# Attention value products split into two column halves of the TensorE array

**Trace summary.** One profiled execution on the slowest core, in us unless ns is written; L12 is line 12 of the kernel. 1 busy time (PEld: TensorE's weight loads), 2 busy tenths in 40 slices (PEclk: granted clock), 3 DMA queues, 4 the chain that ended last, 5 costly groups with the idle time before them and its releaser, 6 DMA issues.

```text
span 956.7 us, 13407 instructions
## 1 busy us (share of the span) xinstructions
PE 949.9 (99%) x4660; PEld 801.3 (84%) x4660; DVE 765.0 (80%) x1464; ACT 490.1 (51%) x800; POOL 118.3 (12%) x128
## 2 busy tenths in 40 slices
PE   9999999999999999999999999999999999999997
PEld 7888888899888888888888888888789888888886
DVE  6789888769578888887898878877678588888884
ACT  7535343688464453445635353465567455443432
POOL 1200000155620000000200000012161420000000
PEclk9999999999999999999999999999999999999999
DMA  9975666242755657477084747516950436665621
GB/s 351 322 243 198 198 210 234 66 144 89 246 194 176 227 171 254 139 240 237 29 291 161 252 153 241 220 48 212 319 174 2 154 110 230 209 227 168 211 96 45
DMA packets 122290, 179.20 MB, mean 187 GB/s; under 512 B 3040, under 2 KB 97400, under 8 KB 121988
## 3 DMA queue, kind: packets, MB, share of 16 engines
q1 hardware_dynamic: 114740, 168.20, 52.2%
q10 hardware_dynamic: 7200, 9.31, 2.9%
q0 software_dynamic: 304, 1.09, 0.4%
HBM read 177.49 MB, written 1.09 MB: 187 GB/s over the span
## 4 chain that ended last, share of the span: by engine, by line
PE 98%; issue 1%; DMA 0%; POOL 0%; ACT 0%; DVE 0%; DVEq 0%; POOLq 0%
PE ps L1346 94%; PE ps L1608 1%; PE ps L1387 1%; PE ps L1360 1%; PE ps L1805 0%; DMA lead<-in_first 0%; PE ps L1769 0%; PE ps L1472 0%; DVE x L1961 0%; DVEq L193 0%; POOLq L193 0%; POOL rstd L920 0%; PE ps L1818 0%; ACT ps L1015 0%; PE ps L1509 0%
## 5 line engine op out<-in xcount | busy, mean ns | idle before, releaser
L1346 PE MATMUL ps<-w_hi,xt_hi 128*128 128x512 f32 (+4 forms) x914 | 351.5, 388 | 0.4 <-ACT w_hi L990 0.4
L1346 PE MATMUL ps<-w_hi,xt_lo 128*128 128x512 f32 (+3 forms) x912 | 348.7, 385 | 0.0
L1346 PE MATMUL ps<-w_lo,xt_hi 128*128 128x512 f32 (+3 forms) x912 | 348.6, 385 | 0.0
L1907 DVE TENSOR_TENSOR w_lo<-raw,w_hi 128x2048 fp32r<-128x2048 f32 (+3 forms) x103 | 225.6, 2229 | 44.7 <-ACT w_hi L953 44.3
L2007 DVE STREAM_TRANSPOSE ps<-h 32x128 f32<-32x128 f32 x624 | 201.4, 323 | 9.2
L1346 PEld LDWEIGHTS ps<-w_hi,xt_hi 128*128 128x128 f32 x914 | 171.3, 188 | 33.9 <-issue 1.4
L1346 PEld LDWEIGHTS ps<-w_hi,xt_lo 128*128 128x128 f32 x912 | 171.1, 188 | 33.3
L1346 PEld LDWEIGHTS ps<-w_lo,xt_hi 128*128 128x128 f32 x912 | 171.1, 188 | 32.7 <-DVE w_lo L1921 0.4
L953 ACT ACTIVATE w_hi<-raw 128x2048 fp32r<-128x2048 f32 (+3 forms) x106 | 192.5, 1863 | 1.3 <-DMA raw<-in_l_ffn_wu 0.8
L1068 ACT ACTIVATE ht_hi<-ps 128x512 fp32r<-128x512 f32 x40 | 24.0, 599 | 285.1 <-DVE ps L2007 284.4
L1346 PE MATMUL ps<-down_hi,ht_hi 128*128 128x512 f32 x320 | 124.9, 390 | 0.0
(11 more groups left out here) (230 smaller groups left out, 816.7 us busy)
## 6 DMA issues: line engine op xcount, KB each, us to landing
raw<-in_l_ffn_wg SPq DMA_DIRECT2D x41, 1024.0 KB, 7.3
raw<-in_l_ffn_wu SPq DMA_DIRECT2D x41, 1024.0 KB, 9.8
raw_down<-in_l_ffn_wd SPq DMA_DIRECT2D x40, 1024.0 KB, 5.0
raw<-in_l_w_in SPq DMA_DIRECT2D x10, 1024.0 KB, 8.8
raw<-in_l_w_out SPq DMA_DIRECT2D x8, 1024.0 KB, 7.0
xn<-in_l_ffn_wd SPq DMA_DIRECT2D x4, 1024.0 KB, 7.8
raw<-in_l_w_in SPq DMA_DIRECT2D x4, 768.0 KB, 6.1
lead<-in_first SPq DMA_DIRECT2D x7, 384.0 KB, 6.2
```

The lines of the kernel that those rows point to most:

```text
L1346: return pe.matmul(dst, lhs, rhs, start=start, stop=stop, skip_group_check=True)
L1907: dve.tensor_tensor(part(w_lo), part(raw), part(w_hi).bitcast(F32), ALU.subtract).then_inc(main_lo, 1)
```

**Starting point.**

| what | value |
|---|---|
| time, median of 3 runs | 958.83 us (958.75 to 959.16) |
| the profiled execution's own time | 958.41 us |
| its span | 956.7 us |
| PE busy | 949.9 us (99%) |
| PEld busy | 801.3 us (84%) |
| DVE busy | 765.0 us (80%) |
| ACT busy | 490.1 us (51%) |
| granted TensorE clock | 0.998 of full speed |

**Computes.**

```python
# layer 0
o_a = band_attention(qa, ka, va, A_WINDOW, rel_bias, sinks)      # "swa"
o_b = causal_block_attention(q, k, kv[..., MLA_NOPE:])           # "mla"
o = jnp.concatenate([o_a, o_b], axis=-1) @ w_out
# layer 1
o_slc = nsa_selected(qc, ks, vs, sel_idx, c_cols)                # "slc"
o_win = band_attention(qc, kw, vw, NSA_WINDOW, c_cols)           # "win"
o_d = moba_attention(qd, kd, vd, rel_bias)                       # "moba"
# in each of them, per head:
p = softmax(q @ k.T * scale + bias)
o = p @ v                                                        # the value product
```

**Change tried.** Each value product over 128 queries becomes two over 64 queries each. The first is placed on columns 0 to 63 of the array and writes PSUM partitions 0 to 63, the second on columns 64 to 127, and writes partitions 64 to 127. Both stream the same 64 columns of values. The order of scores, turns and values in the loop stays.

```diff
+PART = P // 2
...
                         for kt in range(t + 1):
-                            ins = mm(ps[:, HEAD_BANK[name, t], hh * HEAD:(hh + 1) * HEAD],
-                                     turned_probs[:, kt * P:(kt + 1) * P], parts[name][3](kt, hh), kt == 0, kt == t)
+                            for at in range(0, P, PART):
+                                ins = pe.matmul(ps[at:at + PART, HEAD_BANK[name, t], hh * HEAD:(hh + 1) * HEAD],
+                                                turned_probs[:, kt * P + at:kt * P + at + PART], parts[name][3](kt, hh),
+                                                start=kt == 0, stop=kt == t, skip_group_check=True, tile_position=(0, at))
                     ins.then_inc(pv_ready, 1)
```

**Effect.** The edit cost 1.0% of the run time.

The changed kernel takes 968.52 us (median, 968.14 to 968.75) beside 958.86 us for the kernel before in the same comparison: ratio 1.0101, 95% interval 1.009 to 1.0112. It is slower, by 9.7 us. The predicted direction came; the predicted size, 983 us with a range of 970 to 991, did not.

The account below looks back on a forecast made before the run. The prediction took TensorE to bound the kernel, attention loops included. Layout changes adding 26 us, less 0 to 3 us for quicker issue, made 24 us more: 983 us, range 970 to 991.

Parts of the forecast that it names:

- TensorE bounds the attention loops: In the attention loops weight loads follow without a gap, so value products' gains or losses on TensorE go almost fully into time.
- Two layout changes of 0.2 us for each group, 66 x 0.4 = 26 us: Around value-product groups, switching between whole array and column tiles empties the array: 0.4 us a group, 26 us added.
- Half loads save at most 0.03 us a product, 3 us in all: In value products, four half loads could issue in about 0.2 us against 0.22 us, gaining at most 3 us.
- The way to the other side: Value products: layout changes free, halves load and stream together, 13 us saved, 946 us; chance of faster by over 0.2%: 0.06.

**Why the direction was right and the size wrong.**

The main cause of the 9.7 us is the change of TensorE's layout from the whole array to column halves and back, at 66 places. Each pair of changes costs about 0.36 us, 24 us in all, of which the halves give back about 13 us. The value products of one loop step form a group, and at each place the array goes into the halves for a group (or for the three that follow each other at a loop's end) and back. A redundant half product ahead of each of the 72 groups in the kernel before made it 32.4 us slower, 0.45 us a group with the product's own time. Issuing the value products of two units together, so that 33 of the 66 places went, brought the changed kernel from 968.5 to 958.3 us, while the same order with whole products cost 1.2 us.

**TensorE bounds the attention loops: right.** The chain that ended last is TensorE for 98% before and after, and what the traces give for each term below turned up in the time nearly in full.

**Two layout changes of 0.2 us for each group, 66 x 0.4 = 26 us: right, slightly high.** In the trace of the changed kernel the first half load of a group starts 0.31 us after the turn's load, where a whole product's started 0.11 us after it: 0.20 us for entering. Leaving is 0.16 us: four half passes and the leaving take 0.27 us, and four passes more add 0.11 us. That is 66 x 0.36 = 23.8 us. Issuing the groups in pairs, with 33 places gone, gives 0.35 us by whole-kernel times. The prediction took the price from the existing column tiles of line 1805, where the load queue stood idle for 0.35 us on entering and 0.41 us on leaving, and estimated that 0.2 us of each would be left here. That the layout has a price could be read there; the cut to 0.2 us was worked out from no row, and that it came so close is partly luck. The Trainium skill's page TensorEngine Tiling (Array Packing), section Tiling Modes, states that a change of the tiling mode drains TensorE; the 0.17 us of idle load queue on entering agree with that.

**Half loads save at most 0.03 us a product, 3 us in all: wrong, and this is the step that failed.** The prediction took about 0.05 us as the least spacing of short passes, since the 32 passes of line 1805 took 1.93 us, and so expected four half passes to need about 0.2 us of the 0.22 us of a whole product. (The same numbers give 1.93 / 32 = 0.06 us, and four times that saves nothing.) But the passes of line 1805 stream 256 columns each over four quarters of the array, and that streaming accounts for their spacing. The chain of the kernel before has the price of such a stream on the whole array:

```profile
240.16 0.66 PE ps L1346 x4
243.56 0.88 PE ps L1346 x6
```

The four are the two passes of a value product and the two of a score with 256 float32 columns streamed; the six have one value product more, 0.22 us. That leaves 0.22 us for each of the two score passes. Four such streams side by side come to one in 0.055 us, an estimate, and the starts at line 1805 are (683.10 - 681.23) / 32 = 0.058 us apart. A half pass streams only 64 columns. The passes of the changed kernel stand 0.027 to 0.029 us apart. A product in halves costs 0.11 us instead of 0.22 us: issuing the halves of 80 products twice cost 9.8 us, 0.12 us each. So 120 products save 120 x 0.11 = 13.2 us. With that term right the sum is 958.8 + 23.8 - 13.2 = 969.4 us, beside 968.5 us measured. Of the 14.5 us by which 983 us was too high, this term makes about 11 us (13.2 us in place of 2 us), the layout price about 2 us, and 0.9 us stay open.

**The way to the other side had half of the truth.** It held that the layout changes are free and that both halves load and stream side by side, for 946 us. The first part is wrong, and the saving it expected of the second, half of each product's 0.22 us, is what came. With the upper half of every value product left out the kernel took 968.25 us, as much as with both, and four passes of the lower half took 0.38 us in the trace up to the next score load, as eight passes of both halves do. Less 0.16 us for leaving, the passes in one half are about 0.055 us apart, and the other half costs nothing more. A pass on the whole array takes 0.11 us with the same 64 columns streamed and 128 loaded, so there it was the load, and not the stream, that set the pace. What runs side by side in the halves is not separated by that run: a load of 64 columns in 0.027 us with streams of 0.055 us side by side would look the same. Nor do the durations of single load records settle it. A 64-column load is shown with 136 ns and a 128-column load of a value product with 191 ns, 55 ns more, but a turn's load, also of 128 columns, is shown with 141 ns. The Trainium skill's page TensorE: Matmul & The Clock Gate, section LDWEIGHTS (loading the stationary operand), gives the load as columns / 1.2 in ns, and an estimate by it is 53 ns for 64 columns. The 0.055 us between the passes of one half alone agree with it, and would make loads side by side the likelier reading; that is not shown.

**The cost per group explains which groups lose.** A group of one product pays 0.36 us and gets 0.11 us back, a loss of 0.25 us. A group of two products loses 0.14 us. With the 24 groups of one product whole again the kernel took 963.1 us, where this sum gives 42 x 0.36 - 96 x 0.11 = 4.6 us over 958.8 us. By this sum column halves pay only at more than three products between two layout changes (0.36 / 0.11 = 3.3). With the groups issued in pairs a place has 120 / 33 = 3.6 products on average (eight places still have two), and that kernel came out level with the kernel before, ratio 0.9996 (0.9986 to 1.0006). Beside the kernel with whole products in the same paired order, at 959.95 us, it is 1.65 us ahead, and none of the ten times of the one reaches those of the other; the sum gives 13.2 - 33 x 0.36 = 1.3 us.

**What to carry to other kernels.**

Splitting a product with a short moving operand into column halves halved its time on TensorE here, where the weight loads were the limit, but the column halves had to be entered and left at a fixed price. Count the layout changes and the products between them before splitting: by the sum of this case four 128-column products have to follow one another to pay for one round trip. A spacing read from another shape is a bound only after asking what sets it there; here the 256 streamed columns of the other shape account for it.

**What the runs showed of the hardware.**

- Entering column halves behind a 128-column turn costs 0.20 us and leaving them behind a 64-column stream 0.16 us. A turn with 32 weight columns and no placement, between loads of 128 columns, shows no such gap. Groups of halves that follow each other pay neither.
- Float32 passes with 64 weight columns and 64 streamed columns, put in turn on both halves of the array, go at 0.027 to 0.029 us each; on one half alone they go at about 0.055 us, and with 128 weight columns on the whole array at 0.11 us. The second half was free: 120 upper half products changed the time from 968.25 to 968.52 us.
